# Block norms placed among the first head's projections, and a new timetable, in an eight-core encoder layer

### What is the reference?

```python
h = rmsnorm(x, g_mix_norm)
z = h @ w_in                  # q, k, v of the attention; q, k, v, gate of the retention; two branch gates
qa, ka = rmsnorm(qa, g_qn), rmsnorm(ka, g_kn)            # per head, two maps of 64
o_a = rmsnorm(softmax(q1 k1^T) v - lam * softmax(q2 k2^T) v, g_sub) * (1 - lam_init)   # chunk-causal
o_r = rmsnorm(retention(qr, kr, vr), g_rn) * silu(g_ret)  # rotary, decay, recurrent state
x = x + (sigmoid(gate_a) * o_a + sigmoid(gate_r) * o_r) @ w_o
x = x + (silu(h2 @ w_ff_gate) * (h2 @ w_ff_up)) @ w_ff_down     # h2 = rmsnorm(x)
y = x + sigmoid(rmsnorm(x) @ w_ple_gate) * (p @ w_ple)
```

### What does the change do?

The first stage is removed. Its work becomes pieces of the table: for each of the 33 blocks a load (LX, on SP), the sum of squares (NS, ACT), the inverse root (NW, now two POOL instructions in place of two of ACT), the scaling (NH, DVE), eight transposes into the shared PSUM bank (NT, PE), the copy straight into the tile that the projection reads (NE, ACT for own blocks and DVE for partner blocks) and the store to `hT_scr` (ND, SP), placed around the first head's steps. From the second head on the blocks are loaded from `hT_scr` as before. Nearly all distances of the table are new; the sample groups' weights go from 1.2 and 0.07 to 1.7 and 0.2 (a prompt group's stays at 0.54), so that the sample streams of a head take 2.79 of its 17 steps in place of 2.02. The head's weight load is waited for in two halves. The working tiles of the norm lie in memory that `mixT`, the attention's output, uses from the third head on. The diff, cut:

```diff
-    return 0.07 if g % 3 == 2 else 1.2
+    return 0.2 if g % 3 == 2 else 1.7
...
+    for b, lb in enumerate(A_ORDER):
+        n = (b + 1) // 2
+        late = 0.0 if lb < NOWN else 0.25
+        put(n - 3.0 + late, "LX", b)
+        put(n - 1.30 + late, "NS", b)
+        put(n - 1.15 + late, "NW", b)
+        put(n - 0.95 + late, "NH", b)
+        put(n - 0.75 + late, "NT", b)
+        put(n - 0.73 + late, "NE", b)
+        put(n - 0.55 + late, "ND", b)
...
-        put(n - 1.5, "LHO", n)
-        if prompt:
-            put(n - 1.5, "LHX", n)
+        if h:
+            put(max(n - 1.5, 16.0), "LHO", n)
+            if prompt:
+                put(max(n - 1.5, 16.0), "LHX", n)
+        put(n - 1.5, "LR", n)
...
-        put(n + 0.20, "EA", n)
-        put(n + 0.22, "VO", n)
-        put(n + 0.30, "RA", n)
-        put(n + 0.30, "PV", n)
+        put(n + 0.22, "EA", n)
+        put(n + 0.26, "VO", n)
+        put(n + 0.34, "RA", n)
+        put(n + 0.36, "PV", n)
         if prompt:
-            put(n + 0.40, "EX", n)
-            put(n + 0.48, "RX", n)
-        put(n + 0.45, "R1", n)
-        put(n + 0.52, "PW", n)
-        put(n + 0.58, "PR", n)
-        put(n + 0.62, "N1", n)
+            put(n + 0.42, "EX", n)
+            put(n + 0.58, "RX", n)
+        put(n + 0.50, "R1", n)
+        put(n + 0.57, "PW", n)
+        put(n + 0.74, "PR", n)
+        put(n + 0.80, "N1", n)
         if prompt:
-            put(n + 0.66, "N2", n)
-        put(n + 0.72, "PQ", n)
-        put(n + 0.74, "KO", n)
-        put(n + 0.70, "EB", n)
-        put(n + 0.78, "G2", n)
-        put(n + 1.05, "TT", n)
-        put(n + 1.10, "TE", n)
+            put(n + 0.84, "N2", n)
+        put(n + 0.90, "PQ", n)
+        put(n + 1.00, "KO", n)
+        put(n + 0.74, "EB", n)
+        put(n + 0.88, "G2", n)
+        put(n + 1.18, "TT", n)
+        put(n + 1.20, "TE", n)
         if not prompt:
-            put(n + 1.15, "KV4", n)
-            put(n + 1.18, "SX", n)
-            put(n + 1.20, "RS", n)
-        put(n + 1.22, "KV", n)
-        put(n + 1.28, "DR", n)
-        put(n + 1.45, "OR", n)
-        put(n + 1.50, "EO", n)
+            put(n + 1.25, "KV4", n)
+            put(n + 1.30, "SX", n)
+            put(n + 1.40, "RS", n)
+        put(n + 1.38, "KV", n)
+        put(n + 1.43, "DR", n)
+        put(n + 1.62, "OR", n)
+        put(n + 1.68, "EO", n)
         if i == 15:
-            put(n + 1.40, "RP", n)
+            put(n + 1.60, "RP", n)
         if i == SAMP:
             put(n - 1.0, "LS", h)
-            put(n + 0.9, "SB", n)
+            put(n + 1.1, "SB", n)
             if h + 1 < NH:
-                put(n + 0.3, "LW", h + 1)
+                put(n + 0.95, "LW", h + 1)
...
-    lag = max(unit_no(0, i) + 1.3 - frac[k] for k, (i, g) in enumerate(HEAD_GROUPS) if g == 0)
+    lag = max(unit_no(0, i) + 1.42 - frac[k] for k, (i, g) in enumerate(HEAD_GROUPS) if g == 0)
     tstart = [17 * h + lag + frac[k] for h in range(NH) for k in range(NHG)] + [17 * NH + lag, 17 * NH + lag + 0.05, 17 * NH + lag + 0.1]
-    put(-1.0, "LC", 0)
-    put(-1.0, "LC", 1)
+    put(0.3, "LC", 0)
+    put(0.6, "LC", 1)
     for b4 in range(2):
         put(tstart[0] - 0.3 + 0.1 * b4, "KC", 0, 0, b4)
-        put(tstart[0] - 0.25 + 0.1 * b4, "KE", 0, 0, b4)
+        put(tstart[0] - 0.28 + 0.1 * b4, "KE", 0, 0, b4)
...
-                put(t + 0.5 * w, "LC", 4 * h + g // 3 + 2)
+                put(t + 0.5 * w + 0.12, "LC", 4 * h + g // 3 + 2)
...
-                tail = max(te + 0.06, tail + 0.3)
+                tail = max(te + 0.06, tail + 0.35)
                 put(tail, "D1", n)
-                put(tail + 0.06, "D2", n)
-                put(tail + 0.10, "D3", n)
-                put(tail + 0.16, "SQ2", n)
-                put(tail + 0.24, "R2", n)
-                put(tail + 0.30, "P2", n)
-                put(tail + 0.44, "D4", n)
-                put(tail + 0.54, "P4", n)
-                put(tail + 0.75, "MX", n)
-                put(tail + 0.80, "ME", n)
+                put(tail + 0.07, "D2", n)
+                put(tail + 0.13, "D3", n)
+                put(tail + 0.20, "SQ2", n)
+                put(tail + 0.28, "R2", n)
+                put(tail + 0.34, "P2", n)
+                put(tail + 0.56, "D4", n)
+                put(tail + 0.66, "P4", n)
+                put(tail + 0.92, "MX", n)
+                put(tail + 0.94, "ME", n)
...
+        st1 = ring(sB, "st1", 3, [128, 3], F32)
...
-            pe.wait_ge(s["ones"], 1)
+            pe.wait_ge(s["id"], 1)
             for piece in PLAN:
                 kind = piece[0]
                 n = piece[1]
-                if kind == "PA":
+                if kind == "NT":
+                    pe.wait_ge(s["hb"], n + 1)
+                    pe.wait_ge(s["tcp"], TBANK[piece])
+                    for kt in range(8):
+                        ins = pe.transpose(out=pT[:, kt * 128:(kt + 1) * 128], in_=hb[n % 2][:, kt * 128:(kt + 1) * 128], identity=ident[:, :])
+                    ins.then_inc(s["tp"], 1)
...
+                if kind == "NS":
+                    act.wait_ge(s["d_xt%d" % (n % 3)], 16 * (n // 3 + 1))
+                    if n > 1:
+                        act.wait_ge(s["sqn"], n - 1)
+                    act.activation(out=junkA[n % 2][:, :], in_=xt[n % 3][:, :], func=AF.Square, accum_out=st1[n % 3][:, 0:1]).then_inc(s["sqn"], 1)
+                elif kind == "NE" and A_ORDER[n] < NOWN:
+                    u = (n + 1) // 2
+                    act.wait_ge(s["tp"], TBANK[("NT", n)] + 1)
+                    if u > 1:
+                        act.wait_ge(s["pb"], u - 1)
+                        act.wait_ge(s["d_so%d" % (u % 2)], 16 * (u // 2))
+                    act.activation(out=hO[u % 2][:, :, :].rearrange("p k t -> p (k t)"), in_=pT, func=AF.Copy).then_inc(s["neo"], 1)
+                    act.wait_ge(s["neo"], u + 1)
+                    act.sem_inc(s["tcp"], 1)
...
+                if kind == "NH":
+                    dve.wait_ge(s["rsn"], n + 1)
+                    if n > 1:
+                        dve.wait_ge(s["tp"], TBANK[("NT", n - 2)] + 1)
+                    dve.scalar_tensor_tensor(out=hb[n % 2][:, :], in0=xt[n % 3][:, :], scalar=st1[n % 3][:, 2:3], in1=gvec[:, :],
+                                             op0=ALU.mult, op1=ALU.mult).then_inc(s["hb"], 1)
+                elif kind == "NE" and A_ORDER[n] >= NOWN:
+                    x = n // 2 - 1
+                    dve.wait_ge(s["tp"], TBANK[("NT", n)] + 1)
+                    if x > 1:
+                        dve.wait_ge(s["px"], x - 1)
+                        dve.wait_ge(s["d_sx%d" % (x % 2)], 16 * (x // 2))
+                    dve.tensor_copy(out=hX[x % 2][:, :, :].rearrange("p k t -> p (k t)"), in_=pT).then_inc(s["nex"], 1)
+                    dve.wait_ge(s["nex"], x + 1)
+                    dve.sem_inc(s["tcp"], 1)
...
-            wait_norm(pool)
-            pool.wait_ge(s["d_const"], 16 * 15)
+            pool.memset(mhalf[:, :], -0.5).then_inc(s["v1"], 1)
             for t in V + Vc:
                 pool.memset(t[:, :, 128:130], 1.0)
-            for t in QTz:
+            for t in QTz[1:]:
                 pool.memset(t[:, :, :], 0.0)
-            pool.memset(mhalf[:, :], -0.5).then_inc(s["ones"], 1)
+            pool.memset(QTz[0][:, :, :], 0.0).then_inc(s["ones"], 1)
+            pool.wait_ge(s["v1"], 1)
             pool.wait_ge(s["ones"], 1)
+            pool.wait_ge(s["d_const"], 16 * 15)
             for piece in PLAN:
                 kind = piece[0]
                 n = piece[1]
-                if kind == "LW":
+                if kind == "NW":
+                    pool.wait_ge(s["sqn"], n + 1)
+                    pool.tensor_scalar(out=st1[n % 3][:, 1:2], in0=st1[n % 3][:, 0:1], scalar1=1.0 / D, scalar2=EPS, op0=ALU.mult, op1=ALU.add).then_inc(s["v1"], 1)
+                    pool.wait_ge(s["v1"], n + 2)
+                    pool.tensor_tensor(out=st1[n % 3][:, 2:3], in0=st1[n % 3][:, 1:2], in1=mhalf[:, 0:1], op=ALU.pow).then_inc(s["rsn"], 1)
...
+                        pool.dma_start(out=W[h % 2][:, 2 * k:2 * k + 2, :], in_=src[:, 2 * k:2 * k + 2, :]).then_inc(s["d_W%s%d" % ("ab"[k // 2], h % 2)], 16)
...
-            wait_norm(sp)
-            sp.wait_ge(s["a_tr"], 33)
-            sp.wait_ge(s["a_rs"], 33)
...
+            for n in range(3):
+                sp.dma_start(out=xt[n][:, :], in_=xblk(A_ORDER[n])).then_inc(s["d_xt%d" % n], 16)
+            sp.dma_start(out=gvec[:, :], in_=bc_rows(g_mix.tensor, 0, D)).then_inc(s["d_gv"], 16)
...
+                if kind == "LX":
+                    if n > 2:
+                        sp.wait_ge(s["hb"], n - 2)
+                        sp.dma_start(out=xt[n % 3][:, :], in_=xblk(A_ORDER[n])).then_inc(s["d_xt%d" % (n % 3)], 16)
+                elif kind == "ND":
+                    lb = A_ORDER[n]
+                    if lb < NOWN:
+                        u = (n + 1) // 2
+                        sp.wait_ge(s["neo"], u + 1)
```

(131 more changed lines are left out.)

### Where does the old version spend its time?

The page is one execution under the profiler, slowest core; times in us unless marked ns, Lnnn a source line. Parts: engine busy times, 40 slices in busy tenths (PEclk is TensorE's granted clock), DMA queues, the critical chain, the costliest instruction groups (busy, mean ns, idle before and its releaser), DMA issues.

```text
span 3035.1 us, 63130 instructions; the slowest of 8 cores (3018.5 to 3035.1 us)
## 1 busy us (share of the span) xinstructions
PE 2317.0 (76%) x16675; PEld 1336.3 (44%) x16675; DVE 1298.3 (43%) x4026; ACT 1254.7 (41%) x3326; POOL 963.4 (32%) x1785
## 2 busy tenths in 40 slices
PE   1226887788688688788788878868748998659996
PEld 1113554455455455455455545545524443324443
DVE  3313644544554454454454455445313344223343
ACT  4412554455365355355455546635622112231113
POOL 1133443434444344344343444434210000311002
PEclk9998999899899899889989989989978999779998
DMA  5586324523713713632542462241064443275451
GB/s 171 172 129 101 74 61 87 90 59 91 96 58 93 96 53 90 85 72 60 99 80 60 97 90 61 63 68 53 24 135 68 69 56 49 81 142 70 66 67 56
DMA packets 320835, 249.70 MB, mean 82 GB/s; under 512 B 156336, under 2 KB 256944, under 8 KB 320496
## 3 DMA queue, kind: packets, MB, share of 16 engines
q0 software_dynamic: 206128, 103.63, 26.5%
q1 hardware_dynamic: 114368, 142.04, 15.8%
HBM read 303.87 MB, written 36.70 MB: 112 GB/s over the span
## 4 chain that ended last, share of the span: by engine, by line
PE 58%; issue 11%; DVE 9%; DMA 7%; POOL 7%; ACT 6%; DVEq 1%; POOLq 0%; ACTq 0%; SPq 0%
PE psum L500 8%; PE psum L512 6%; PE psum L624 6%; PE psum L1092 6%; PE psum L594 5%; PE psum L1098 5%; PE psum L1114 5%; DMA Kc<-ck 4%; PE psum L521 3%; POOL rs L935 2%; PE psum L1130 2%; PE psum L1070 2%; PE psum L580 1%; DVE hb L455 1%; ACT PT L699 1%
## 5 line engine op out<-in xcount | busy, mean ns | idle before, releaser
L699 ACT ACTIVATE PT<-psum 128x512 bf16<-128x512 f32 x960 | 566.8, 603 | 555.8 <-PE psum L594 550.1
L624 PE MATMUL psum<-V,PT 128*128 128x129 bf16 x4352 | 441.2, 226 | 125.5 <-DVE oasb L835 110.7
L594 PE MATMUL psum<-QTz,KT 128*128 128x256 bf16 x2176 | 430.1, 280 | 68.8 <-ACT PT L699 67.9
L624 PEld LDWEIGHTS psum<-V,PT 128*128 128x128 bf16 x4352 | 324.7, 100 | 247.6 <-issue 161.8
L500 PE MATMUL psum<-W,hO 128*128 128x512 bf16 x1088 | 322.4, 424 | 53.5 <-DMA W<-w_in 43.2
L521 PE MATMUL psum<-W,hO 128*128 128x512 bf16 x1088 | 285.8, 387 | 0.0
L594 PEld LDWEIGHTS psum<-QTz,KT 128*128 128x128 bf16 x2176 | 174.6, 100 | 181.5 <-issue 106.5
L512 PE MATMUL psum<-W,hX 128*128 128x448 bf16 x1024 | 240.1, 358 | 0.0
L1200 ACT ACTIVATE sg<-psum 128x512 bf16<-128x512 f32 (+1 forms) x110 | 58.7, 533 | 417.0 <-PE psum L1092 417.0
L935 POOL TENSOR_TENSOR rs<-v,mhalf 128x6 f32<-128x6 f32 (+1 forms) x136 | 179.3, 1318 | 37.1 <-POOL v L930 36.8
L1092 PE MATMUL psum<-hT,Wg 128*128 128x512 bf16 (+1 forms) x880 | 182.9, 351 | 5.1 <-ACT hT L1180 3.1
(11 more groups left out here) (167 smaller groups left out, 4173.7 us busy)
## 6 DMA issues: line engine op xcount, KB each, us to landing
hO<-hT_scr SPq DMA_DIRECT2D x136, 256.0 KB, 2.7
hX<-hT_scr SPq DMA_DIRECT2D x128, 256.0 KB, 3.4
W<-w_in POOLq DMA_DIRECT2D x32, 512.0 KB, 13.7
Kc<-ck POOLq DMA_DIRECT2D x32, 512.0 KB, 8.4
Vc<-cv POOLq DMA_DIRECT2D x32, 512.0 KB, 11.0
rtb<-c_rt SPq DMA_DIRECT2D x136, 96.0 KB, 2.5
Wg<-w_g POOLq DMA_DIRECT2D x20, 512.0 KB, 5.7
Wu<-w_u POOLq DMA_DIRECT2D x20, 512.0 KB, 7.6
```

Of the source, the lines that this page charges most:

```text
L594: ins = pe.matmul(pS[k % 2][:, kb_ * 256:(kb_ + 1) * 256], lhsT=KT[h % 2][:, sl * 128:(sl + 1) * 128], rhs=Q[:, :, :].rearrange("p m q -> ...
L624: ins = pe.matmul(pOa[:, m * 129:(m + 1) * 129], lhsT=Pt[:, kb_ * 256 + m * 128: kb_ * 256 + (m + 1) * 128], rhs=V[h % 2][:, sl, 0:129], s ...
L699: act.activation(out=Pt[:, :], in_=Sk, func=AF.Exp, scale=0.125).then_inc(s["e"], 1)
```

### What were the times without the change?

| what | value |
|---|---|
| time, median of 3 runs | 3039.13 us (3039.02 to 3039.92) |
| the profiled execution: its time, its span | 3036.64 us, 3035.1 us |
| busy share of the span, PE / DVE / ACT / POOL | 76% / 43% / 41% / 32% |
| spans of the eight cores | 3018.5 to 3035.1 us |
| mean granted clock of the eight cores, as a share of full speed | 0.916 to 0.921 |
| one head's period (from one head's wait for a cached-key load to the next head's: 756.43 and 1002.36 us) | 246 us |
| PE busy in 160 to 200 us, and in 400 to 600 us | 0.00 of 40, and 154.91 of 200 us |

### What happened to the run time?

The edit saved 5.6% of the run time.

| kernel | median, us | ratio to before, 95% interval |
|---|---|---|
| before | 3039.07 (3035.55 to 3039.92) | 1 |
| after | 2863.74 (2858.81 to 2886.43) | 0.944 (0.9389 to 0.9491) |

The kernel became 175 us faster. Medians are over all runs of a kernel; leaving out the executions in which one die ran slower at a lower granted clock moves none of them by more than 3.3 us. The page after is of core 1, the page before of core 3; from here on both kernels are read on core 1, whose spans are 3034.9 and 2857.3 us.

The account below looks back on a forecast made before the run. Through the attention stage the kernel was taken as bound by PE and its queue order. A net 100 us from the norms plus 55 us from eight heads, 155 us, gave about 2885 us, 8 in 10 between 2815 and 2965.

Parts of the forecast that it names:

- The stage of norms: Ahead of the first projection: taken off the path, projections start about 155 us earlier; 55 us charged back, net gain 100 us.
- The payment: In the first head: norms come back as 33.4 us of PE transposes and some 20 us of waits, charged 55 us.
- The start: Ahead of the first projection: first block, constants and the weight load of 16.89 us remain, about 45 us in all.
- Cached keys: PE's waits in every head: streams over 2.79 steps, not 2.02, give each about 2.8 us more to land; 5 us per head.
- Waits for DVE: PE's waits in every head for DVE to empty a PSUM bank: may shrink by 2 us per head.
- 55 from the heads: Eight heads together, from shorter waits for cached keys and for DVE: about 55 us gained.

### Why was the prediction right, and where its steps were wrong?

**The outcome.** Forecast was 2885 us (2815 to 2965), faster; 2863.74 came. The main cause is that the stage of norms left the path. With the norms moved and every distance of the old timetable kept, the kernel took 2933.03 us, 106 us less than before; with the new timetable and the old stage of norms it took 2969.54 us, 70 us less. Together that is 176 us, the 175 us measured.

**The stage of norms, forecast 155 us earlier and 55 us paid back, net 100.** Right in mechanism and nearly in size. The first head's mark (a product that each head has once) came 149.7 us earlier, and the first head took 30.2 us longer (33.3 us with the old timetable). The payment was sized too high: the 264 transposes were charged at the 33.4 us that they took before and took 22.5 us between other work. Over the first head's window PE was busy 16.2 us longer (191.99 to 208.16) and idle about 13 us longer. The start was put at 45 us, with the whole weight load of 16.89 us ahead of it. The first projection began at 36.32 us, on the first half of the weights, and then stood until 49.65 us for the second half, as the load was a piece of 25.65 us. One cost was put at nothing: with the norms moved alone, heads two to seven took 12 us longer than before, with 13.2 us more waiting for cached keys, whose loads landed later after they were issued. Why they did is open.

**Cached keys, forecast 5 us per head less waiting from spreading the streams.** Wrong in direction. The wait rose from 11.2 to 18.5 us per head (67.4 and 110.8 us in six heads). The failed step is that spreading four streams over 2.79 steps would give each load 2.8 us more to land. The load of a stream starts when the stream two back has freed its buffer, and the timetable puts the first use of the new keys only half a group's width behind that. With the new weight this went from 0.12 to 0.16 of a step (a group's weight, 1.2 or 1.7, times 17 steps, over a head's sum of weights, 83.32 or 87.84, and halved), about 0.6 us of a 14.5 us step. The same change moved the load 0.12 of a step later in POOL's queue, 1.7 us. The load of a head's third stream was issued 0.55 us after its buffer was free before, and 2.8 us after it in the new kernel. Between the two uses of that buffer PE had 1.5 to 2.5 us of other pieces before, and none after. With that 0.12 alone taken back the load was issued after 0.55 us again, the kernel took 2832.82 us, and the wait for cached keys was 20.3 us shorter in six heads that were 20 us shorter. With the sample weights alone put back, the streams not spread, it took 2797.75 us, 66 us less than the whole change. So spreading, as it stood in this kernel, was not a gain of 40 us over eight heads, but a loss of 66. In six heads 29.9 us of that loss are waits for cached keys and 14.6 us waits for DVE to empty a bank. What spreading costs without the 0.12 was not measured: no run with the new distances has both put back.

**Waits for DVE, forecast 2 us per head.** Right in direction, far too small. The waits for DVE to empty a bank went from 16.4 to 10.3 us per head (98.1 and 61.9 us in six), and to 7.9 with the streams not spread. The new distances by themselves, with the norms moved and the old sample weights, were worth 135 us (2933.03 to 2797.75). In six heads they made these waits 55.9 us shorter, 9.3 us per head and not 2, PE's busy time 27.0 us and its waits for the exponentials 17.0 us. A piece of DVE that waits for POOL's root (of a norm) holds up the emptying of a bank behind it in DVE's order: with the norm of the keys put back alone as close behind its root as it was, DVE waited 73 us longer for the root and PE 17.2 us longer for the bank, and the kernel took 14 us more (2812.07). The largest part that was isolated is the tail, the pieces behind a block's last group: with its old distances alone the kernel took 2853.86 us, 56 us more, and DVE stood 75.7 us in six heads for the root of the attention output's norm, in place of 11.4. The other 65 us of the 135 were not taken apart, and single steps put back need not add up.

**The clock, not in the forecast.** 30 of the 39 us that heads two to seven gained are PE busy time for the same instructions, with a granted clock of 0.94 in place of 0.92. In one head before (703 to 949 us) the clock fell to half, 1.2 GHz, in seven stretches, each in or just behind a wait of PE; in one after (578 to 816 us) in three, two of them about twice as long as the longest before. Summed over that head as one minus the granted share they are 18.8 and 15.4 us; over the six heads, about 116 us in 40 stretches before and 92 us in 20 after. The price is seen behind the 9.66 us wait for cached keys: four 128x512 products took 1.90 us there at 632.59, and 1.02 us at 611.06, ahead of it. The Trainium skill ("TensorE: Matmul & The Clock Gate", part 1 on the clock gate) states that the slow clock is the default and that activity releases it; the trace agrees, with full speed back later in the same run of work (a 128x448 group of eight took 1.69 us at 637.46, and one of four 0.93 us at 613.75, ahead of the wait).

**Two errors that cancelled.** The forecast had 100 us from the norms and 55 from the heads. Measured were 106 and 70, but the 70 is 135 from the distances less 66 from the spreading. That the sum came within 21 us of the measured time was in part luck, for reasons that were half wrong.

### What carries over to other kernels?

A serial stage ahead of a pipelined one can be folded into the pipeline's first round at little cost where the engines have room there: 150 us came off the front for 30 paid in the first head and, with the norms moved alone, 12 in the next six. In a timetable, room between a load and its first use has to be counted from the event that releases the buffer, not from the length of the whole stream, and a load must not stand in an in-order queue behind compute that waits for something else. Changes of many distances should be measured apart: here one weight cost 66 us and one place in a queue 31 us (which may be a part of the 66) inside a change that was 175 us faster.

### What did the runs show that was not expected?

- The clock that PE was granted moved with where its idle time lay: with 9 us less idle time in six heads it was busy 30 us less. Half as many stretches at half clock (20 in place of 40) gave back about 24 us of full clock; that fewer, longer waits are the reason was not tested by itself.
- Two edits that made DVE wait longer for POOL by about as much differed in price: with 73 us more at the norm of the keys the kernel took 14 us more, with 64 us more at the tail 56 us more. The second edit moved pieces on four engines, so the price is not that of the wait alone.
- The first weight load was a piece of 25.65 us after and 16.38 us before, on the same core. Between 20 and 50 us after, three blocks of x of 512 KB each and a store of 256 KB were issued beside the weights; between 180 and 202 us before, only the weights and the cached keys and values were. That this is the reason was not tested.
